# The small matmuls of an encoder layer, issued bank by bank instead of alternating between row halves and banks

**Trace summary.** The page is one execution under the profiler, slowest core; times in us unless marked ns, Lnnn a source line. Parts: engine busy times, 40 slices in busy tenths (PEclk is TensorE's granted clock), DMA queues, the critical chain, the costliest instruction groups (busy, mean ns, idle before and its releaser), DMA issues.

```text
span 1163.7 us, 22359 instructions
## 1 busy us (share of the span) xinstructions
PE 1031.6 (89%) x8474; PEld 991.0 (85%) x8474; DVE 769.8 (66%) x1289; ACT 552.8 (48%) x1048; POOL 306.7 (26%) x280
## 2 busy tenths in 40 slices
PE   4889779989999898999868897799999998989987
PEld 3889779989889798889758797799898887988986
DVE  4976964675468776576558869546654776765763
ACT  3775434443325555455257654345443345545542
POOL 2462520443420002221024524215514100032110
PEclk9889989999989999999968899899899998999999
DMA  6543323324214334547254353233242252444563
GB/s 179 168 120 110 109 73 92 91 61 121 74 45 138 97 113 119 144 137 208 93 130 145 109 138 86 77 101 100 56 115 59 73 146 73 125 130 117 168 187 110
DMA packets 136023, 131.96 MB, mean 113 GB/s; under 512 B 14172, under 2 KB 134244, under 8 KB 135780
## 3 DMA queue, kind: packets, MB, share of 16 engines
q1 hardware_dynamic: 128454, 129.40, 39.5%
q10 hardware_dynamic: 7454, 1.05, 0.5%
HBM read 127.27 MB, written 3.15 MB: 112 GB/s over the span
## 4 chain that ended last, share of the span: by engine, by line
PE 31%; DVE 10%; ACT 3%; issue 2%; POOL 2%; DMA 1%; ACTq 1%; SPq 0%; POOLq 0%; DVEq 0%
PE pj L599 6%; PE pj L601 5%; PE pj L600 5%; PE mb L722 5%; DVE w_low L1325 3%; PE mb L593 1%; PE mb L599 1%; PE mb L600 1%; PE mb L601 1%; DMA ring<-in_w_in 1%; ACT w_high L1017 1%; DVE big L1400 1%; ACT big L1022 1%; POOL big L1833 1%; PE mb L872 0%
## 5 line engine op out<-in xcount | busy, mean ns | idle before, releaser
L1325 DVE TENSOR_TENSOR w_low<-ring,w_high 128x512 fp32r<-128x512 f32 x464 | 349.9, 778 | 216.6 <-ACT w_high L1017 214.8
L1017 ACT ACTIVATE w_high<-ring 128x512 fp32r<-128x512 f32 x464 | 287.1, 630 | 322.4 <-PE pj L601 234.9
L599 PE MATMUL pj<-w_high,h_high 128*128 128x256 f32 x1184 | 350.4, 296 | 26.8 <-DVE w_low L1325 26.7
L600 PE MATMUL pj<-w_low,h_high 128*128 128x256 f32 x1184 | 340.8, 288 | 0.0
L601 PE MATMUL pj<-w_high,h_low 128*128 128x256 f32 x1184 | 340.3, 287 | 0.0
L599 PEld LDWEIGHTS pj<-w_high,h_high 128*128 128x128 f32 x1184 | 233.5, 197 | 32.5 <-issue 31.2
L600 PEld LDWEIGHTS pj<-w_low,h_high 128*128 128x128 f32 x1184 | 233.5, 197 | 2.0 <-issue 1.9
L601 PEld LDWEIGHTS pj<-w_high,h_low 128*128 128x128 f32 x1184 | 233.0, 197 | 0.0
L1022 ACT ACTIVATE big<-mb 128x512 f32<-128x512 f32 (+2 forms) x188 | 99.9, 559 | 101.6 <-PE mb L722 50.7
L722 PE MATMUL mb<-big 128*128 128x128 f32 x1024 | 133.8, 286 | 13.2 <-POOL big L1833 11.4
L722 PEld LDWEIGHTS mb<-big 128*128 128x128 f32 x1024 | 126.9, 201 | 18.4 <-POOL big L1833 13.5
(11 more groups left out here) (256 smaller groups left out, 1760.7 us busy)
## 6 DMA issues: line engine op xcount, KB each, us to landing
ring<-in_w_in SPq DMA_DIRECT2D x368, 256.0 KB, 3.0
ring<-in_w_branch SPq DMA_DIRECT2D x64, 256.0 KB, 3.2
ring<-in_w_out SPq DMA_DIRECT2D x32, 256.0 KB, 3.0
out_x<-btm SPq DMA_DIRECT2D x12, 256.0 KB, 3.8
btm<-out_x SPq DMA_DIRECT2D x8, 256.0 KB, 4.8
tab<-in_table SPq DMA_DIRECT2D x1, 1340.0 KB, 7.9
btm<-in_x SPq DMA_DIRECT2D x4, 256.0 KB, 4.6
mid<-in_w_in ACTq DMA_DIRECT2D x4, 64.0 KB, 4.6
```

The lines of the kernel that those rows point to most:

```text
L599: mm(o, r32(a), r32(b), start=start, stop=False, skip_group_check=True)
L600: mm(o, r32(a), r32(b_low), start=False, stop=False, skip_group_check=True)
L1017: f(r32(w_high[:, u % PARTS]), ring[:, u % RAW], ACT.Copy).then_inc(w_rounded, 1)
L1325: tt(r32(w_low[:, u % PARTS]), ring[:, u % RAW], w_high[:, u % PARTS], ALU.subtract).then_inc(w_split, 1)
```

**Starting point.**

| | us |
|---|---|
| median of 3 runs | 1168.0 (1165.58 to 1168.46) |
| the profiled execution, its own time | 1165.58 |
| its span in the profile | 1163.7 |
| TensorE matmuls (PE) busy | 1031.6 (89%) |
| TensorE weight loads (PEld) busy, overlapping | 991.0 (85%) |
| VectorE (DVE) busy | 769.8 (66%) |
| ScalarE (ACT) busy | 552.8 (48%) |
| GpSimd (POOL) busy | 306.7 (26%) |
| mean granted TensorE clock | 0.948 |

**Task.**

```python
def _gated_delta(q, k, v, g, beta):          # branch a, both directions, chunks of 64 tokens
    ...
    def step(state, inp):
        qk_n, qd_n, kd_n, u_n, w_n, gt_n = inp
        v_new = u_n - jnp.einsum('bhcd,bhde->bhce', w_n, state)
        o = jnp.einsum('bhcd,bhde->bhce', qd_n, state) + jnp.einsum('bhij,bhje->bhie', qk_n, v_new)
        state = state * gt_n[..., None, None] + jnp.einsum('bhcd,bhce->bhde', kd_n, v_new)
        return state, o

def _neighbourhood_attention(q, k, v, rpb):  # branch b, 8 heads of 64
    ...
    s = jnp.einsum('bhrqd,bhrkwd->bhrqkw', qg, kw).astype(F32) * (dh ** -0.5)
    ...

def _mlstm_chunked(q, k, v, ig, lf):         # branch d, both directions, chunks of 64 tokens
    ...
        s = jnp.einsum('bhid,bhjd->bhij', q_n, k_n) * jnp.exp(d_log - m[..., None])
        inter = jnp.exp(m_inter - m)
        numer = inter[..., None] * jnp.einsum('bhid,bhde->bhie', q_n, c_st) + jnp.einsum('bhij,bhje->bhie', s, v_n)
    ...
        c_st = dec[..., None, None] * c_st + jnp.einsum('bhcd,bhce->bhde', wk, v_n)
    ...

def reference(x, norm_g, w_in, conv_a, ...):
    for l in range(DEPTH):                   # DEPTH 2, SEQ 256, D_MODEL 1024
        h = _rms(x, norm_g[l])
        p = jnp.einsum('bsd,de->bse', h, w_in[l])
        ...
        y_a = _mixer_deltanet(a_qkv, a_a, a_b, a_z, ...)
        y_b = _mixer_natten(b_qkv, b_z, ...)
        y_c = _mixer_gqa(c_q, c_k, c_v, c_z, ...)
        y_d = _mixer_mlstm(d_q, d_k, d_v, d_i, d_f, d_o, d_z, ...)
        ys = jnp.stack([y_a, y_b, y_c, y_d], axis=2)
        proj = jnp.einsum('bsnw,nwd->bsnd', ys, w_branch[l])
        gates = jax.nn.sigmoid(gate_logits.reshape(B, S, N_BRANCH, D_MODEL))
        merged = jnp.sum(gates * proj, axis=2)
        x = x + jnp.einsum('bsd,de->bse', merged, w_out[l])
    return x
```

**Modification.** In five places of TensorE's queue the loops are nested the other way. The scores of branch b (`b_score`), the q-k products of branch d (`d_prep`), its numerators and state updates (`d_scan`) and the state updates of branch a (`scan_o`) now finish all products of one bank, and signal it, before they wait for and start the next bank. Products of the state with `qdT` and `mqT` are now each followed at once by the full product into the same region, with `start=True` at each of them. The number and the shapes of the products are unchanged, and no other engine's program is touched.

```diff
--- before.py
+++ after.py
@@ -773,25 +773,23 @@
                         pe.wait_ge(*released(("qkdt", s)))
                         pe.wait_ge(*(released(("ws", s)) if s else (vn_ready, 1)))
                         pe.wait_ge(*room(mb[5], ("o", s)))
-                        o = [mb[5].t[:, h * P:(h + 1) * P] for h in range(H)]
-                        for h in range(H if s > 0 else 0):
-                            for half in range(2):
-                                mm(o[h][rows_of(half)], qdT[:, j, h, rows_of(half)], st[:, half ^ KIND_OF[s], h],
-                                   start=(h == 0), stop=False, skip_group_check=True)
                         for h in range(H):
-                            last = mm(o[h], qkd[:, s, h], vn[:, h], start=(s == 0), stop=True, skip_group_check=True)
+                            o = mb[5].t[:, h * P:(h + 1) * P]
+                            if s > 0:
+                                for half in range(2):
+                                    mm(o[rows_of(half)], qdT[:, j, h, rows_of(half)], st[:, half ^ KIND_OF[s], h],
+                                       start=True, stop=False, skip_group_check=True)
+                            last = mm(o, qkd[:, s, h], vn[:, h], start=(s == 0), stop=True, skip_group_check=True)
                         last.then_inc(mb[5].full, 1)
                         if s == STEPS - 1:
                             return
                         pe.wait_ge(scaled_uw, 4 * s + 4)
                         for d in range(2):
-                            pe.wait_ge(*room(mb[4 + d], ("kv", s, d)))
-                        for h in range(H):
-                            for d in range(2):
-                                r = rows_of(half_of(d, s))
-                                last = mm(mb[4 + d].t[:, h * P:(h + 1) * P], kd[r, j, h], vn[r, h], start=True, stop=True)
-                                if h == H - 1:
-                                    last.then_inc(mb[4 + d].full, 1)
+                            b, r = mb[4 + d], rows_of(half_of(d, s))
+                            pe.wait_ge(*room(b, ("kv", s, d)))
+                            for h in range(H):
+                                last = mm(b.t[:, h * P:(h + 1) * P], kd[r, j, h], vn[r, h], start=True, stop=True)
+                            last.then_inc(b.full, 1)
 
                     def y_turn(name, t, bank, n):
 
@@ -848,13 +846,11 @@
                     def b_score(t, q):
                         pe.wait_ge(*released(("nqk", 1, 1)))
                         for par in range(2):
-                            pe.wait_ge(*room(mb[par], ("bs", t, q, par)))
-                        for m in range(2):
-                            for par in range(2):
-                                r = rows_of(par)
-                                last = mm(mb[par].t[:, m * S:(m + 1) * S], nqT[r, 2 * q + m, t * P:(t + 1) * P], nkT[r, 2 * q + m, :], start=True, stop=True)
-                                if m == 1:
-                                    last.then_inc(mb[par].full, 1)
+                            b, r = mb[par], rows_of(par)
+                            pe.wait_ge(*room(b, ("bs", t, q, par)))
+                            for m in range(2):
+                                last = mm(b.t[:, m * S:(m + 1) * S], nqT[r, 2 * q + m, t * P:(t + 1) * P], nkT[r, 2 * q + m, :], start=True, stop=True)
+                            last.then_inc(b.full, 1)
 
                     def b_turn(t, q):
                         for par in range(2):
@@ -881,13 +877,11 @@
                         for t in range(NT):
                             pe.wait_ge(*released(("mt", t)))
                             for par in range(2):
-                                pe.wait_ge(*room(mb[2 + par], ("mqk", t, par)))
-                            for m in range(2):
-                                for par in range(2):
-                                    r = rows_of(par)
-                                    last = mm(mb[2 + par].t[:, m * P:(m + 1) * P], mqk_T[r, t, m], mqk_T[r, t, 2 + m], start=True, stop=True)
-                                    if m == 1:
-                                        last.then_inc(mb[2 + par].full, 1)
+                                b, r = mb[2 + par], rows_of(par)
+                                pe.wait_ge(*room(b, ("mqk", t, par)))
+                                for m in range(2):
+                                    last = mm(b.t[:, m * P:(m + 1) * P], mqk_T[r, t, m], mqk_T[r, t, 2 + m], start=True, stop=True)
+                                last.then_inc(b.full, 1)
 
                     def d_rows(s):
                         j = s % 2
@@ -913,30 +907,26 @@
                         if s > 0:
                             pe.wait_ge(*released(("mkv", s - 1, 1)))
                         for par in range(2):
-                            pe.wait_ge(*room(mb[par], ("num", s, par)))
-                        o = [[mb[par].t[:, m * w:(m + 1) * w] for m in range(2)] for par in range(2)]
-                        for m in range(2 if s > 0 else 0):
-                            for half in range(2):
-                                for par in range(2):
-                                    r = rows_of(par)
-                                    mm(o[par][m][rows_of(half)], mqT[r, s, m, rows_of(half)], cst[r, half ^ KIND_OF[s], m],
-                                       start=(m == 0), stop=False, skip_group_check=True)
-                        for par in range(2):
+                            b, r = mb[par], rows_of(par)
+                            pe.wait_ge(*room(b, ("num", s, par)))
                             for m in range(2):
-                                last = mm(o[par][m], mS[:, s, 2 * m + par], vaug[:, t, 2 * m + par], start=(s == 0), stop=True, skip_group_check=True)
-                            last.then_inc(mb[par].full, 1)
+                                o = b.t[:, m * w:(m + 1) * w]
+                                if s > 0:
+                                    for half in range(2):
+                                        mm(o[rows_of(half)], mqT[r, s, m, rows_of(half)], cst[r, half ^ KIND_OF[s], m],
+                                           start=True, stop=False, skip_group_check=True)
+                                last = mm(o, mS[:, s, 2 * m + par], vaug[:, t, 2 * m + par], start=(s == 0), stop=True, skip_group_check=True)
+                            last.then_inc(b.full, 1)
                         if s == STEPS - 1:
                             return
                         pe.wait_ge(scaled_d, 2 * s + 2)
                         for d in range(2):
-                            pe.wait_ge(*room(mb[2 + d], ("mkv", s, d)))
-                        for m in range(2):
-                            for par in range(2):
-                                for d in range(2):
-                                    r = rows_of(half_of(d, s))
-                                    last = mm(mb[2 + d].t[rows_of(par), m * w:(m + 1) * w], wk[r, s, 2 * m + par], vaug[r, t, 2 * m + par], start=True, stop=True)
-                                    if m == 1 and par == 1:
-                                        last.then_inc(mb[2 + d].full, 1)
+                            b, r = mb[2 + d], rows_of(half_of(d, s))
+                            pe.wait_ge(*room(b, ("mkv", s, d)))
+                            for m in range(2):
+                                for par in range(2):
+                                    last = mm(b.t[rows_of(par), m * w:(m + 1) * w], wk[r, s, 2 * m + par], vaug[r, t, 2 * m + par], start=True, stop=True)
+                            last.then_inc(b.full, 1)
 
                     def branch(n, c):
                         pe.wait_ge(y_split, BRANCHES.index(n) + 1)
```

**Estimate beforehand.** The prediction took TensorE to set the pace (busy 325 of 350 us from 230 to 580 us). Lost overlap of +15.3 us, less 4 for waits and 1 for hand-over, gave about +10: 1178 us, range 1169 to 1187.

**Outcome.** The edit cost 1.2% of the run time.

| | before | after |
|---|---|---|
| median, us | 1166.79 (4 runs, 1164.21 to 1168.46) | 1180.34 (4 runs, 1178.98 to 1182.14) |
| ratio to before, 95% interval | | 1.0118 (1.0091 to 1.0147) |
| span of the profiled execution, us | 1163.7 | 1179.9 |
| PE busy, us | 1031.6 | 1053.5 |
| DVE / ACT busy, us | 769.8 / 552.8 | 769.8 / 552.4 |

The change made the kernel 1.2% slower, 13.6 us. VectorE and ScalarE did the same work, the mean clock was the same, and TensorE was busy 21.9 us longer.

A forecast was written before the change was run, and what follows sets the result against it.

The forecast's parts named there:

- The step that failed: Numerators of the scans: pairs and full products kept, only in another order, for which the prediction counted nothing.
- That term: Numerators of branch d: four quadrants at 42 ns become two column halves at 69 ns, +2.6 us.
- neighbours that share their rows and one bank do not overlap: Scores, q-k products, state updates and branch d's numerators: 64-row products lose their overlap, sum +15.3 us.
- state updates of branch a: In `scan_o`: records go from 82 ns to 117 ns without overlap, +3.4 us.
- Scores of branch b: In `b_score`: 64 records lose their overlap at +93 ns each, +6.0 us.
- q-k products of branch d: In `d_prep`: records go from 94 to 117 ns, +0.7 us.
- State updates of branch d: In `d_scan`: four quadrants at 42 ns become two column halves at 69 ns, +2.6 us.
- The terms given back: Bank waits before scores, branch a's updates and q-k products: a third of 12.4 us, -4; earlier first-bank hand-over, -1.

**Why the prediction was right, and which of its steps was not.**

The time came out as forecast, 1180.34 us against 1178 us in a range of 1169 to 1187, slower as said; the reason was mostly another one, and that the number fits is luck. The main cause of the measured outcome is that in the numerators of the two scans TensorE now changes its array shape after every pair of products. The pair's products write 64 partitions each (shape 128*64 or 64*64), the product behind it uses the whole array (128*128). Grouped by shape, a scan step of branch a took 2.18 us and one of branch d 1.76 us; alternating, with seven changes of shape within the step instead of one, each takes 3.22 us. In branch a that is (3.22 - 2.18) / 6 = 0.17 us for a change. Branch d lost 0.42 us more. There the pairs of both halves of the rows had run side by side before (16 records in 0.60 us, where branch a's 16 records, which use all the rows, take 1.02), and each pair is alone now, which makes the same 0.42; this share is worked out from the two steps and was not tested by itself. Over the 12 steps it made +14.6 us, 26.9 to 41.5.

- The runs show it from both sides. With only the numerators in the new order the kernel took 1181.71 us against 1168.13 (ratio 1.0127, 1.0110 to 1.0143). With the numerators put back and all the rest changed it took 1162.05 us (0.9955, 0.9939 to 0.9972).
- It is the change of shape and not the data. With the alternation kept but each whole product separated from the pair that it adds to, a turn (one pair and one whole product) still took 0.78 us, and the kernel 1172.71 us with five changes instead of seven. With the pair replaced by one product on the whole array into the same region (one direction's state for all tokens), a turn took 0.45 us and the kernel 1160.98 us. The Trainium skill, "TensorEngine Tiling (Array Packing)", Key Properties, says "Changing tiling mode (not just tile) drains the TensorE"; this case's trace agrees, at 0.17 us a change at a granted clock of 1.00. The weight loads show it too: they stand still for 0.17 us ahead of the first load in the whole-array shape, once a step before and four times after.
- The step that failed: the prediction put the numerators' pairs and whole products down as the same work in another order, and counted nothing for the order. Their steps went from 26.9 to 41.5 us, +14.6. It had only +2.6 for them, for branch d's four quadrants becoming two column halves. That term fits the 6 times 0.42 = 2.5 us above; the other 12 us are changes of shape.
- The step "neighbours that share their rows and one bank do not overlap" was right for the state updates of branch a and wrong or too large elsewhere. At one clock the updates went from 1.16 to 1.91 us each, six times, +4.5 us where +3.4 was forecast. With both bank waits in front, so that nothing but the order differed, they took 1.68 us: 0.52 us each, 3.1 us, are the order, and the rest comes from the second bank's wait, which holds its products back until 0.76 us after the first bank's. Scores of branch b: forecast +6.0, measured +2.6 at one clock (8.9 to 11.5), nearly all of it in two of the eight groups, where the second bank comes free 1.2 us after the first and the halves run one after the other (2.35 us instead of 1.13); the other six take 1.14 us against 1.13 for eight records. q-k products of branch d: forecast +0.7, measured +0.2. State updates of branch d: forecast +2.6, measured +0.1. Where both banks were free in these three places, one half of the rows has at most four records or quick quadrant products before the other half's follow, and the two banks' products overlapped although they stood one behind the other in the program.
- The Trainium skill, "TensorE: Matmul & The Clock Gate", What overlaps and what doesn't, has weight loads overlap with running products only where the group of rows differs, and products start strictly in order. That alternating rows lets loads overlap fits the 1.16 us. The strict order does not fit: on all rows the records of branch c's scores, with as many columns, start 0.22 us apart (four take 1.03 us, one 0.38), so eight strictly in order would take about 1.9 us and not 1.14, and in the changed kernel, in a group of scores with both banks free, the second bank's first product started 0.01 us after the first bank's first, 0.74 us before the first bank's last. There the measurement decides.
- The prices of that step came from busy sums of whole groups. These hold stretches at a clock of 0.50, where a group of scores takes 2.08 us instead of 1.13 and an update of branch a 2.08 instead of 1.16, so the 169 and 82 ns a record that it used are 141 and 73 ns at full clock.
- The terms given back were sized too low, not wrong in kind. The second bank's wait now falls behind the first bank's products, and the waits ahead of the touched groups fell by 9.0 us (16.0 to 7.0) where 4 were forecast. This is no gain of 9 us, since part of the longer streaming is its other side: wait and products of an update took 1.94 us before and 1.91 after, those of a long-waiting group of scores 3.29 and 3.01. With the numerators put back, moving both waits in front again took the kernel from a ratio of 0.9955 to 1.0005, about 6 us, of which the updates of branch a show 3.3 us (2.46 us with the wait against 1.91). How much an earlier hand-over of the first bank gives by itself was not separated: that run equals the kernel before, though its six state updates of branch a take 0.5 us longer each (1.68 against 1.16), so something of up to 3 us may have come back that way.
- So the forecast of +10 us was +15.3 of lost overlap less 5, and what the traces show at one clock is +14.6 in the numerators, +7.4 of other streaming, and -9.0 of waits, +13.0 in all against 13.6 us by the medians. The errors cancelled: a missing cost of 12 us in the numerators (14.6 less 2.6), an overlap loss in the other places of 12.7 where 7.4 were measured, and 4 us too little given back. The spans of the two profiled executions differ by 3 us more than this sum; that remainder was not traced to a cause.

**What to carry to other kernels.**

Group small products by the shape of the array that they use: finish all products on a half or a quadrant, then all on the whole array, even if regions of a bank then stay open longer. Ask at every loop that is turned whether the innermost neighbours now differ in shape; four turns that took 2.18 us grouped took 3.22 us here. Apart from that, wait for a bank right ahead of its own first product. With the numerators grouped that was worth about 0.5% here; next to the alternating numerators the same waits showed no gain (1.0118 with them, 1.0127 without). Compare busy sums of small groups at one clock, by the timeline. And don't expect a few products with the same rows in a row to cost their overlap before it is seen in the trace.

**What the runs showed of the hardware that was not expected.**

- A change between a part of the array and the whole array costs 0.17 us, more than a whole record of 128 columns at its pace of 112 ns. The rows of the matmuls show no wait for it, only a larger distance of the starts; the rows of the weight loads show 0.17 us of idle time, put down to "issue", ahead of the first whole-array load. For both part shapes (128*64 and 64*64) a turn takes the same 0.79 us.
- Adding to a region of a bank right after it was written costs nothing that shows: 112 ns a record, as for independent products.
- Products queued bank by bank overlapped across row halves without being interleaved in the program, with four records a bank fully (1.14 us against 1.13 for eight), with eight records a bank in part (1.68 us against 1.16 for sixteen; the second bank's first product started 0.53 us after the first bank's). What limits it was not measured.
